# The projections b, c and u by seven products of quarter size, with two of each unit's weight sums on GpSimd

**Profile.** The page is one execution under the profiler, slowest core; times in us unless marked ns, Lnnn a source line. Parts: engine busy times, 40 slices in busy tenths (PEclk is TensorE's granted clock), DMA queues, the critical chain, the costliest instruction groups (busy, mean ns, idle before and its releaser), DMA issues.

```text
span 1527.9 us, 20126 instructions
## 1 busy us (share of the span) xinstructions
PE 1489.7 (98%) x8418; PEld 880.6 (58%) x8418; DVE 442.1 (29%) x800; ACT 199.8 (13%) x371; POOL 16.3 (1%) x27
## 2 busy tenths in 40 slices
PE   8999999999999999999999999999999999998997
PEld 3444788885445745755755655655655655654443
DVE  7577344107203111112112112021121120120774
ACT  1300212000004011011011011011011011000310
POOL 0003000000000000000000000000000000000000
PEclk9999999999999999999999999999999999999999
DMA  9834344554337899999999999999999999999630
GB/s 391 298 129 165 124 124 124 179 179 165 138 129 288 360 429 427 429 427 428 429 428 429 428 429 428 426 427 427 430 427 429 428 429 428 426 428 424 264 138 28
DMA packets 45369, 499.07 MB, mean 327 GB/s; under 512 B 4968, under 2 KB 7176, under 8 KB 13064
## 3 DMA queue, kind: packets, MB, share of 16 engines
q1 hardware_dynamic: 42336, 492.85, 78.7%
q10 hardware_dynamic: 2984, 5.52, 1.2%
HBM read 494.68 MB, written 3.67 MB: 326 GB/s over the span
## 4 chain that ended last, share of the span: by engine, by line
PE 86%; DMA 9%; ACTq 2%; DVE 2%; issue 1%; ACT 0%; SPq 0%; DVEq 0%
PE ps L1563 23%; PE ps L1584 14%; PE ps L1400 11%; PE ps L1517 8%; PE ps L1439 7%; PE ps L1351 7%; PE ps L1656 6%; PE ps L1545 6%; DMA xa<-in_moe 4%; DMA ring<-in_moe 4%; ACTq L528 1%; PE ps L1273 1%; PE ps L1219 0%; PE ps L1573 0%; DMA ring<-in_w_qkv 0%
## 5 line engine op out<-in xcount | busy, mean ns | idle before, releaser
L1563 PE MATMUL ps<-ring,xa 128*64 128x256 f32 x3584 | 395.2, 381 | 4.8 <-DMA ring<-in_moe 4.8
L1563 PEld LDWEIGHTS ps<-ring,xa 128*64 128x64 f32 x3584 | 256.1, 138 | 138.1 <-DMA ring<-in_moe 7.5
L1584 PE MATMUL ps<-ring,work 128*64 128x512 f32 x896 | 196.2, 594 | 1.5 <-DMA ring<-in_moe 1.0
L1400 PE MATMUL ps<-xa,ring 128*128 128x256 f32 x768 | 173.8, 382 | 3.1 <-ACT ring L574 3.1
L1119 DVE TENSOR_TENSOR h<-ps,h 128x512 f32<-128x512 f32 x128 | 88.5, 692 | 248.2 <-PE ps L1545 248.2
L1400 PEld LDWEIGHTS ps<-xa,ring 128*128 128x128 f32 x768 | 144.1, 191 | 22.7 <-issue 3.9
L1112 DVE TENSOR_TENSOR work<-ps,work 128x256 f32<-128x256 f32 x32 | 13.6, 425 | 428.4 <-PE ps L1563 428.4
L1584 PEld LDWEIGHTS ps<-ring,work 128*64 128x64 f32 x896 | 63.1, 137 | 122.5 <-issue 117.8
L1517 PE MATMUL ps<-work,xn 128*128 128x128 f32 x1024 | 120.9, 276 | 0.0
L1517 PEld LDWEIGHTS ps<-work,xn 128*128 128x128 f32 x1024 | 116.8, 192 | 6.2 <-issue 6.2
L1545 PE MATMUL ps<-bias,work 128*128 128x512 f32 x256 | 114.8, 599 | 0.0
(11 more groups left out here) (234 smaller groups left out, 929.9 us busy)
## 6 DMA issues: line engine op xcount, KB each, us to landing
ring<-in_moe SPq DMA_DIRECT2D x168, 2048.0 KB, 24.9
xa<-in_moe SPq DMA_DIRECT2D x24, 2048.0 KB, 27.9
ring<-in_w_qkv SPq DMA_DIRECT2D x24, 1024.0 KB, 11.2
ring<-in_w_in SPq DMA_DIRECT2D x32, 768.0 KB, 4.3
ring<-in_wo SPq DMA_DIRECT2D x16, 1024.0 KB, 4.8
ring<-in_gate SPq DMA_DIRECT2D x16, 1024.0 KB, 18.9
xa<-in_xT SPq DMA_DIRECT2D x4, 512.0 KB, 8.3
h<-in_x SPq DMA_DIRECT2D x2, 1024.0 KB, 21.9
```

Source lines behind the costliest of these rows:

```text
L1400: m = nc.tensor.matmul(ps[:, j // 2, j % 2 * S:(j % 2 + 1) * S], w[:, j * P:(j + 1) * P], xT[:, k, :], start=(k == 0 and j % 2 == 0), stop ...
L1563: m = nc.tensor.matmul(ps[SLOTS * half:SLOTS * (half + 1), 2 + 2 * e + w, 0:SUB], xg[:, k, SLOTS * e:SLOTS * (e + 1)], rows[:, kk, SUB * h ...
L1584: m = nc.tensor.matmul(ps[SLOTS * e:SLOTS * (e + 1), 4 + c, :], hidT[:, e, k % 2, SLOTS * (k // 2):SLOTS * (k // 2 + 1)], rows[e][:, k, :] ...
```

**Old kernel.**

| what | value |
|---|---|
| measured, median of 3 (lowest to highest) | 1531.02 us (1530.6 to 1531.31) |
| the profiled execution: its own time, and its span | 1529.66 us, 1527.9 us |
| TensorE busy | 1489.7 us, 98% |
| VectorE, ScalarE, GpSimd busy | 442.1, 199.8, 16.3 us |
| products of b, c and u (L1400), busy | 173.8 us, 768 records |
| products of q, k and v (L1351), waiting before them | 7.5 us for the first weights |
| expert products (L1563, L1584), waiting for weights | 4.8 + 2.3 + 1.0 us |
| DMA from HBM, mean over the span | 326 GB/s |

**Task.**

```python
xn = rms_norm(h, g_mix[i])
proj = xn @ w_in[i]
q, k, v, gate_b, gate_c, u = jnp.split(proj, splits, axis=-1)      # six parts of 1024 columns
attn_out = diff_attention(q, k, v, ...)
cu = gate_c * u
z = rms_norm_per_group(gate_b * (causal_conv3(cu) + conv_b))
h = h + jnp.concatenate([attn_out, z], axis=-1) @ w_o[i]
h = h + hierarchical_moe(rms_norm(h, g_ffn[i]), ...)               # 32 experts, top 2 of the best group
gate = jax.nn.sigmoid(rms_norm(h, g_ple[i]) @ w_ple_gate[i])
h = h + gate * (p[i] @ w_ple_proj[i])
```

**Patch.**

- b, c and u are made by six blocks (b0, c0, u0, b1, c1, u1: 512 output channels each) of seven products in place of eight, the weights still on partitions as the stationary side: 6 blocks x 8 pairs of k tiles x 7 products x 2, each 128 x 128 weights with 128 tokens. Weights come as 24 units of 1 MB in a layout of their own.
- For each unit VectorE makes the first sum (two differences at once), and from unit 3 on GpSimd makes the second and the third. GpSimd also makes the four sums of x, after it has scaled x. ScalarE copies one product of each block and VectorE merges the rest into b, c or u (`g_merge`).
- The attention goes one unit for each unit of weights, with the same small steps; the turning of o and its way out of PSUM, and half of the convolution, are in the same loop on VectorE.
- The ring of dense weights has 5 slots in place of 8; tiles have moved; three pairs of slots of the experts' first weights are loaded during the `w_o` product.
- Turning q and k is spread over other steps, and ScalarE issues the two transfers of the bias table later in its order. The q, k, v and `w_o` units are moved as whole rows.

```diff
-DENSE_RING = 8
+DENSE_RING = 5
...
-CHUNKS = (("b_c", 3072, 1536), ("c_u", 4608, 1536))
+G_BLOCKS = ("b0", "c0", "u0", "b1", "c1", "u1")
+X_UNITS = 24
+G_UNITS = 24
+POOL_FROM = 3
...
-        oT = xn[:, 1, :].rearrange("p (k s) -> p k s", k=HEADS)
-        x_t = [ring[:, 12, :].rearrange("p (j n) -> p j n", j=4), ring[:, 13, :].rearrange("p (j n) -> p j n", j=4),
-               work[:, 0:2048].rearrange("p (j n) -> p j n", j=4)]
+        oT = ring[:, 6, :].rearrange("p (k s) -> p k s", k=HEADS)
+        x_t = [ring[:, slot, :].rearrange("p (j n) -> p j n", j=4) for slot in (12, 13, 5)]
+        g_t = [ring[:, slot, :].rearrange("p (a j n) -> p a j n", a=2, j=4) for slot in (12, 13, 5)]
         x_u = ring[:, 9, :].rearrange("p (j n) -> p j n", j=4)
         x_s = ring[:, 10:12, :].rearrange("p a n -> p (a n)").rearrange("p (j b s) -> p j b s", j=4, b=8)
-        v = ring[:, 8, :].rearrange("p (t n) -> p t n", t=T)
-        gate_b = ring[:, 9, :].rearrange("p (g s) -> p g s", g=GROUPS)
-        gate_c = ring[:, 10, :].rearrange("p (g s) -> p g s", g=GROUPS)
+        v = ring[:, 6, :].rearrange("p (t n) -> p t n", t=T)
+        gate_b = ring[:, 8, :].rearrange("p (g s) -> p g s", g=GROUPS)
+        gate_c = ring[:, 7, :].rearrange("p (g s) -> p g s", g=GROUPS)
         z = gate_c
-        cu = ring[:, 11, :].rearrange("p (g s) -> p g s", g=GROUPS)
+        cu = xn[:, 1, :].rearrange("p (g s) -> p g s", g=GROUPS)
...
+        def g_unit_used(eng, n):
+
+            if n % 4 < 3:
+                eng.wait_ge(s_bcu, 3 * (n // 4) + n % 4 + 1)
+            else:
+                eng.wait_ge(s_bcu_p, 7 * (n // 4) + 7)
+
+        def g_bank(blk, p):
+
+            return (4 * blk + ENDS.index(p) // 2) % 6
+
+        def g_sum_ready(eng, n, which):
+
+            if n < POOL_FROM:
+                eng.wait_ge(s_bcu_t, 3 * n + which)
+            elif which == 1:
+                eng.wait_ge(s_bcu_t, 2 * POOL_FROM + n + 1)
+            else:
+                eng.wait_ge(s_bcu_t2, 2 * (n - POOL_FROM) + which - 1)
+
+        def g_views(n):
+
+            i = X_UNITS + n
+            unit = ring[:, i % DENSE_RING, :]
+            first = unit.rearrange("p (a m) -> p a m", a=2)[:, :, 0:512].rearrange("p a (k n) -> p a k n", k=2)
+            return unit.rearrange("p (a k n) -> p a k n", a=2, k=2), g_t[(i + 2) % 3], first
+
+        def bank_ended(blk, p):
+
+            return 7 * blk + min(ENDS.index(p) // 2 * 2 + 2, 7)
+
...
+                sp.dma_start(ring[:, slot, :], dense_source(name, k)).then_inc(dense_in[slot], 16)
+                if i == X_UNITS + G_UNITS + DENSE_RING - 1:
+                    sp.wait_ge(s_bcu_p, 7 * len(G_BLOCKS))
+                    sp.wait_ge(s_bcu_c, 4 * len(G_BLOCKS))
+                    for u in (10, 12):
+                        load_moe(0, u, moe_in)
+                if i == X_UNITS + G_UNITS + DENSE_RING + 5:
+                    sp.wait_ge(s_zsq, 4)
+                    load_moe(0, 8, moe_in)
+            for u in (0, 2, 4, 6, 14):
...
-            for k in range(KT):
-                x_step_used(pool, 16 + k // 2)
-                nc.gpsimd.tensor_tensor(xT[:, k, :], xT[:, k, :], x_rstd[:], ALU.mult).then_inc(s_xT_n, 1)
+            for b in range(8):
+                x_step_used(pool, 16 + b)
+                for k in (2 * b, 2 * b + 1):
+                    nc.gpsimd.tensor_tensor(xT[:, k, :], xT[:, k, :], x_rstd[:], ALU.mult).then_inc(s_xT_n, 1)
+                a11, a12 = xT[:, 2 * b, 0:P], xT[:, 2 * b + 1, 0:P]
+                a21, a22 = xT[:, 2 * b, P:S], xT[:, 2 * b + 1, P:S]
+                pool.wait_ge(s_xT_n, 2 * b + 2)
+                nc.gpsimd.tensor_tensor(x_s[:, 0, b, :], a21, a22, ALU.add).then_inc(s_bcu_s, 1)
+                nc.gpsimd.tensor_tensor(x_s[:, 2, b, :], a11, a21, ALU.subtract).then_inc(s_bcu_s, 1)
+                pool.wait_ge(s_bcu_s, 4 * b + 1)
+                nc.gpsimd.tensor_tensor(x_s[:, 1, b, :], x_s[:, 0, b, :], a11, ALU.subtract).then_inc(s_bcu_s, 1)
+                pool.wait_ge(s_bcu_s, 4 * b + 3)
+                nc.gpsimd.tensor_tensor(x_s[:, 3, b, :], a12, x_s[:, 1, b, :], ALU.subtract).then_inc(s_bcu_s, 1)
+            for n in range(POOL_FROM, G_UNITS):
+                rows, t, _ = g_views(n)
+                g_sum_ready(pool, n, 1)
+                nc.gpsimd.tensor_tensor(t[:, :, 2, :], rows[:, :, 1, 256:512], t[:, :, 0, :], ALU.subtract).then_inc(s_bcu_t2, 1)
+                g_sum_ready(pool, n, 2)
+                nc.gpsimd.tensor_tensor(t[:, :, 3, :], t[:, :, 2, :], rows[:, :, 1, 0:256], ALU.subtract).then_inc(s_bcu_t2, 1)
...
+            def g_first(blk):
+
+                if blk:
+                    act.wait_ge(s_bcu_c, 4 * blk)
+                else:
+                    act.wait_ge(s_x_c, 12)
+                act.wait_ge(s_bcu_p, bank_ended(blk, 1))
+                nc.scalar.activation(x_u[:, 0, 0:256], ps[:, g_bank(blk, 1), 0:256], ACT.Copy).then_inc(s_bcu_p1, 1)
...
+                    lambdas()
+                if n in (13, 14, 15):
+                    qkT_evac(n - 13)
+                if n == 14:
                     dve.wait_ge(s_lam, 2)
                     link(nc.vector.tensor_tensor(lam[:, 0:1], lam[:, 2:3], lam[:, 3:4], ALU.subtract))
                     link(nc.vector.tensor_scalar(lam[:, 1:2], lam[:, 0:1], LAM_INIT, None, ALU.add))
-                if n in (14, 15):
-                    qkT_evac(n - 14)
                 if n == 16:
-                    qkT_evac(2)
                     qkT_evac(3)
                     x_merge(1, q_k[:, :, 1024:2048])
                 if n == 18:
                     qk_squares(1)
                 if n == 19:
                     qk_scale(1)
-                if n in (22, 23):
-                    qkT_evac(n - 18)
-            qkT_evac(6)
-            qkT_evac(7)
-            x_merge(2, v)
-            dve.wait_ge(s_bias_ready, 1)
-
+                if n in (21, 22, 23):
+                    qkT_evac(n - 17)
             def o_square(u):
 
                 dve.wait_ge(s_o, u + 1)
@@ -872,49 +921,87 @@
                 nc.vector.scalar_tensor_tensor(sq_junk[:], ou, 1.0, ou, ALU.mult, ALU.mult,
                                                accum_out=o_ss[:, u:u + 1]).then_inc(s_o_ss, 1)
 
-            for u in range(UNITS + 1):
...
+            def g_right(n):
+
+                i = X_UNITS + n
+                slot = i % DENSE_RING
+                dve.wait_ge(dense_in[slot], 16 * (i // DENSE_RING + 1))
+                dense_used(dve, i - 3)
+                rows, t, first = g_views(n)
+                nc.vector.tensor_tensor(t[:, :, 0:2, :], rows[:, :, :, 256:512], first, ALU.subtract).then_inc(s_bcu_t, 1)
+                if n >= POOL_FROM:
+                    return
+                dve.wait_ge(s_bcu_t, 3 * n + 1)
+                nc.vector.tensor_tensor(t[:, :, 2, :], rows[:, :, 1, 256:512], t[:, :, 0, :], ALU.subtract).then_inc(s_bcu_t, 1)
+                dve.wait_ge(s_bcu_t, 3 * n + 2)
+                nc.vector.tensor_tensor(t[:, :, 3, :], t[:, :, 2, :], rows[:, :, 1, 0:256], ALU.subtract).then_inc(s_bcu_t, 1)
+
+            def g_merge(blk):
+
+                u = [x_u[:, j, 0:256].rearrange("p (c n) -> p c n", c=2) for j in range(4)]
+                dst, half = (gate_b, gate_c, cu)[blk % 3], blk // 3
+
+                def product(p):
+                    dve.wait_ge(s_bcu_p, bank_ended(blk, p))
+                    c0 = ENDS.index(p) % 2 * 256
+                    return ps[:, g_bank(blk, p), c0:c0 + 256].rearrange("p (c n) -> p c n", c=2)
+
+                def to(t, c):
+                    return dst[:, 4 * half + 2 * c:4 * half + 2 * c + 2, t * P:(t + 1) * P]
+                dve.wait_ge(s_bcu_p1, blk + 1)
+                link(nc.vector.tensor_tensor(u[1], product(6), u[0], ALU.add))
+                nc.vector.tensor_tensor(to(0, 0), product(2), u[0], ALU.add).then_inc(s_bcu_c, 1)
+                link(nc.vector.tensor_tensor(u[2], product(7), u[1], ALU.add))
+                link(nc.vector.tensor_tensor(u[3], product(5), u[1], ALU.add))
+                nc.vector.tensor_tensor(to(1, 1), product(5), u[2], ALU.add).then_inc(s_bcu_c, 1)
+                nc.vector.tensor_tensor(to(0, 1), product(3), u[3], ALU.add).then_inc(s_bcu_c, 1)
+                nc.vector.tensor_tensor(to(1, 0), u[2], product(4), ALU.subtract).then_inc(s_bcu_c, 1)
+                if blk % 3 == 2:
+                    dve.wait_ge(s_bcu_c, 4 * blk + 4)
+                    groups = slice(4 * half, 4 * half + 4)
+                    nc.vector.tensor_tensor(cu[:, groups, :], cu[:, groups, :], gate_c[:, groups, :], ALU.mult).then_inc(s_cu, 1)
+
...
+            g_right(0)
+            qkT_evac(7)
+            x_merge(2, v)
+            g_right(1)
+            g_right(2)
+            dve.wait_ge(s_bias_ready, 1)
+            for u in range(G_UNITS):
+                if u % 4 == 3:
+                    g_merge(u // 4)
+                if u < UNITS:
+                    logits(u)
```

(204 more changed lines are left out.)

56 lines of the change are left out of this document (14 added, 42 removed).

**Predicted.** TensorE was taken to set the time in the stage of b, c and u. Savings of 13 us at best (products 8, waits 3.1 and 2.5) less 4 us of new waits gave -9 us: 1522 us, range 1513 to 1531.

**After the run.** Run time went down by 1.6%.

The change made the kernel faster by 24.7 us: 1506.14 us, median of 4 runs (1505.30 to 1506.94), against 1530.81 us for the kernel before in the same comparison (1529.35 to 1531.31). The ratio is 0.984, with a 95% interval from 0.9823 to 0.9857. The prediction had forecast 1522 us with a range from 1513 to 1531.

A forecast was written before the change was run, and what follows sets the result against it.

The forecast's parts named there:

- What bounds the stage: Stage of b, c and u: TensorE sets the time and hardly waits, so savings there are all on the path.
- The price of a narrow product: Stage of b, c and u: 118 ns a record of 128 columns, 1344 records 159 us against 167, saving about 8 us.
- the wide price: Stage of b, c and u before the change: 217 ns a record, 768 records for 384 products of 256 columns, 167 us.
- A wait inside the stage: Before the first b_c product: a TensorE wait of 3.1 us that can go.
- The early waits: Before the transposes of q and k: TensorE waits of 2.5 us that can go.
- New waits for VectorE: Stage of b, c and u: 2 to 4 us of waits for turned weights and merged banks; 4 entered the sum.
- The strongest way to slower: GpSimd and VectorE slow each other, two sums exceed 7.5 us a unit, GpSimd paces 21 units: about 1540 us; slower 0.08.
- The experts: Expert stage: should shift whole; its ring of slots is already full at its start, so earlier loads add little.

**Why the prediction was wrong.**

The direction and the place were right; the size was off by a factor of 2.7 (9 us forecast, 24.7 measured), and the time lay below the range. The main cause of the gain is that b, c and u take seven products in place of eight, at nearly the same price for each column: 768 records at 215.8 ns, 165.7 us, became 1344 at 111.6 ns, 150.0 us, which is 15.7 us, all of it on TensorE's path. Two runs show both halves. The plain products split into two of 128 columns lengthened the stage from 191.01 to 196.70 us, so narrow products alone cost 5.7 us; an eighth product put back into the changed kernel lengthened it from 172.45 to 191.75 us, and the kernel from 1506.1 to 1525.2 us. The second cause is a wait of the kernel before that is gone: with the slow clock that followed it, it had cost 5.0 us.

- **What bounds the stage: right.** The prediction said that TensorE sets the time of the stage and that work taken off it lies on the path. The eighth product cost 19.3 us of its 21.4 (192 records at 111.6 ns); the other 2.1 hid waits for VectorE.
- **The price of a narrow product: the step that failed.** It was taken as 118 ns a record, the busy time of 64 records of the gather (the products of 128 columns that pick the experts' tokens), 7.58 us, divided by 64, and made the seven-product form worth 8 us. Those 64 records are two short runs, and the busy time of each ends with the whole last record, 275 ns at a pace of 111.6. That tail is 5.1 of the 6.8 ns of error for each record; the rest is the first record of one run, which came 213 ns before the next. The chain shows the other run, 32 records in 3.57 us from start to start. The 217 ns for the wide product came from one long run, where the tail disappears, so the two prices were not of one kind. 6.8 ns on 1344 records is 9 us, more than half of what the form gains; the wide price, 1.2 ns too high on 768 records, took 1 us of that back. The Trainium skill, "TensorE: Matmul & The Clock Gate", section "LDWEIGHTS (loading the stationary operand)", gives a load of 128 columns as 128 / 1.2 ns; that is an estimate of 107 ns for each record's load. The trace's pace of 111.6 ns lies just above it, and not at 118; that the load sets the pace is shown by no run.
- **A wait inside the stage: wrong in place, and its second price not seen.** The prediction put 3.1 us ahead of the stage's first product and counted them alone. They lay in its middle, at 263 to 266 us of the kernel before, where the second chunk's first product waited for scores, maximum, exponential and then ScalarE's emptying of a bank. Behind the wait the granted clock was 0.50 for 3.4 us, and 12 records took 4.51 us in place of 2.59: 5.0 us in all. The changed kernel takes its banks in rotation and has neither the wait nor the slow clock.
- **The early waits: right.** 2.5 us before the turning of q and k were named; the stage of q, k and v fell from 154.94 to 151.96 us, 3.0 us. Two more waits of 0.36 and 0.16 us for merged banks went too, and the four cost 3.7 us from the start of one product to the next; against that the first products of the changed kernel ran at half pace for longer, 1.0 us of loss more in its profiled execution, and no run shows why. With the old order put back into the changed kernel the stage took 156.69 us: the waits came back, and a new one of 1.3 us for a late unit of weights with them.
- **New waits for VectorE: overestimated, and their cause mistaken.** 2 to 4 us of waits for turned weights and merged banks were expected, and 4 entered the sum. The stage lost 2.15 us: with all weight sums on VectorE it took 170.30 us in place of 172.45. (The profile lists 1.3 us of idle time for these waits; from start to start they cost 2.15.) So it was GpSimd's share that made them, not VectorE's load. The strongest way to slower, both engines slowing each other until GpSimd paces the stage, had the right mechanism and a wrong size: GpSimd's two sums took 2.6 us of a unit, not 7.5, and it was VectorE's small operations that were held up.
- **The experts: the sum right, the reason incomplete.** The stage kept its length (920.98 and 921.04 us) and moved as a whole. The prediction said that early loads add little because the slots are full at the start. Without them the stage takes 923.29 us and the kernel 1508.7. In the kernel before the first load was issued 73 us ahead of the first expert product, and seven loads had landed by then; in the changed kernel without the early loads it was 44 us and five, and the early ones bring it back to seven. That the ring of 5 slots in place of 8 is the reason is read from the order of the program, not from a run. The early loads bring nothing over the kernel before and are needed by the change.
- **What is left.** One more difference lies at the end: the gate stage to the end of the span is 1.3 us shorter (106.5 against 107.8 us), in the stretch after VectorE's last addition. All kernels with the change have it and both without it do not. No run was made for its cause.

The terms together: 15.7 (products), 5.0 (bank wait and slow clock), 3.0 (stage of q, k and v), 1.3 (the end) and 0.15 us (an earlier first product), less 2.15 of new waits for VectorE, make 23.0, which is what lies between the two spans. The forecast of 9 us missed 14.0 of them: 7.7 by the prices of the products, 1.9 by the slow clock, 1.9 by the new waits, 1.3 by the end, and 1.2 by small items (0.5 in q, k and v, 0.15 at the start, and 8 + 3.1 + 2.5 = 13.6 written as 13). Nothing in the runs ties these misses to each other.

**What to carry to other kernels.**

Take the price of a product from start to start, over a long run or along the chain, and compare like with like: busy time divided by records counts the tail of the last record in every short run, and an error of 6% in a price can decide whether a form that saves one product in eight is worth it. Look behind a wait as well as at it: here 3.1 us of standing still were followed by 3.4 us at half clock, and removing the wait gave back both. When a ring of buffers is made smaller, look at every other user of the DMA engines near it: in the kernel with 8 slots neither the early bias transfer nor the late first loads of the experts showed a price, and with 5 the first came with a new wait of 1.3 us and the second with an experts' stage 2.3 us longer (no run changed the ring alone). And work moved to GpSimd can cost VectorE more than it takes off, where both read SBUF at the same time.

**What the runs showed of the hardware that was not expected.**

VectorE was held up by GpSimd, one operation at a time. L986 and L987 are the two small operations that scale a unit's attention weights; L541 and L543 are GpSimd's sums. The timeline of the changed kernel at 242 us (start us, us, engine line op):

```profile
242.43 1.28 POOL L541 TENSOR_TENSOR ring<-ring 128x512 f32<-128x512 f32 x1 [4.01 <-DVE ring L931]
242.46 1.26 DVE L986 TENSOR_TENSOR inv_sum<-inv_sum,lam 128x1 f32<-128x1 f32 x1
...
243.76 1.38 DVE L987 TENSOR_SCALAR work<-work,inv_sum 128x128 f32<-128x128 f32 x1
243.79 1.27 POOL L543 TENSOR_TENSOR ring<-ring 128x512 f32<-128x512 f32 x1
```

and of the kernel with all sums on VectorE:

```profile
244.27 0.16 DVE L986 TENSOR_TENSOR inv_sum<-inv_sum,lam 128x1 f32<-128x1 f32 x1
```

An operation of 0.16 us took 1.26 us beside a GpSimd sum of 1.28 us and ended with it. Over the stage L986 and L987 took 40.7 us in place of 8.0; these 32.7 us are more than the 29.8 us (42 at 710 ns) for which VectorE could have made GpSimd's 42 sums itself. Operations with an input in PSUM kept their time (L971 691 ns without and 688 ns with GpSimd's sums), but none of them ran while a GpSimd sum did, so this trace does not say whether they would be held up. The Trainium skill, "SBUF — State Buffer", section "SBUF: two separate sides", calls the port pair that VectorE and GpSimd share "an **exclusive lock**, not a bandwidth split", which an operation with two SBUF inputs or in a two-port mode needs. This trace agrees: the short operation lasted as long as the GpSimd one beside it. Who comes first is less clear: L987 is recorded 0.03 us ahead of its sum, and took 1.38 us all the same.

GpSimd's own differences of 512 elements took 1275 to 1312 ns, less than twice the 929 ns of its products of 256 elements in the kernel before, so its price was not in proportion to the elements.

TensorE's granted clock fell in or just behind its longest waits. In the kernel before it was 0.50 (1.2 GHz) from 267 to 270.5 us, behind the wait of 3.1 us that ended at 266.2, and again from 957 to 963 us, where TensorE stood still for 5.6 us until 958.3. The changed kernel, whose longest wait in the stage of b, c and u is 0.6 us, keeps 1.00 there.
